# Skip, sum and gate products of the last mLSTM head: from GpSimd in three operations to VectorE in two

### What does this kernel compute?

```python
hs = h_f + h_b
mu = jnp.mean(hs, axis=-1, keepdims=True)
var = jnp.mean(jnp.square(hs - mu), axis=-1, keepdims=True)
hs = (hs - mu) * lax.rsqrt(var + LN_EPS)
hs = jnp.transpose(hs, (0, 2, 1, 3)).reshape(B, S, ML_W) * norm_g
y = ((hs + skip * xc) * jax.nn.silu(z)).astype(x.dtype)
```

### What was edited?

The GpSimd part of the stage is deleted. VectorE gets a function `finish(f)`, which for a tile does skip product and sum in one operation and the gate product in a second. It is called for tiles 0, 1 and 2 behind steps 7, 10 and 13 of the last head's loop, and for tile 3 behind the loop, ahead of `invert(LAST)`. The last product on GpSimd, of tile 4, goes to VectorE beside that of tile 5.

```diff
+    FINISH_AT = {7: 0, 10: 1, 13: 2}
...
+            def finish(f):
+                x = xcT[:, f, :]
+                dve.wait_ge(s["keys_ready"], 4 * ML_HEADS)
+                dve.wait_ge(s["vectors_loaded"], 32)
+                dve.wait_ge(s["scaled"], 2 * f + 2)
+                dve.scalar_tensor_tensor(out=x, in0=x, scalar=skip[:, f:f + 1], in1=scaled[:, f % 2, :], op0=ALU.mult, op1=ALU.add).then_inc(s["summed"], 1)
+                dve.wait_ge(s["summed"], f + 1)
+                dve.wait_ge(s["silu_done"], f + 1)
+                dve.tensor_tensor(x, x, zT[:, f, :], ALU.mult).then_inc(s["gated"], 1)
...
                     if h < LAST:
                         prepare(h + 1, u)
+                    elif u in FINISH_AT:
+                        finish(FINISH_AT[u])
             statistics(U * ML_HEADS - 1)
             variance(U * ML_HEADS - 2)
             variance(U * ML_HEADS - 1)
+            finish(EARLY_TILES - 1)
             invert(LAST)
             normalise(LAST, range(TILES))
...
-            dve.tensor_tensor(xcT[:, 5, :], xcT[:, 5, :], zT[:, 5, :], ALU.mult).then_inc(s["gated"], 1)
-
-        @block.gpsimd
-        def _(pool):
-            pool.wait_ge(s["vectors_loaded"], 32)
-            pool.wait_ge(s["keys_ready"], 4 * ML_HEADS)
-            for f in range(EARLY_TILES):
-                x = xcT[:, f, :]
-                pool.tensor_tensor(x, x, skip[:, f:f + 1].to_broadcast([P, SEQ]), ALU.mult).then_inc(s["pool_steps"], 1)
-                pool.wait_ge(s["pool_steps"], f + 1)
-                pool.wait_ge(s["scaled"], 2 * f + 2)
-                pool.tensor_tensor(x, x, scaled[:, f % 2, :], ALU.add).then_inc(s["summed"], 1)
-                pool.wait_ge(s["summed"], f + 1)
-                pool.wait_ge(s["silu_done"], f + 1)
-                pool.tensor_tensor(x, x, zT[:, f, :], ALU.mult).then_inc(s["gated"], 1)
-            pool.wait_ge(s["silu_done"], EARLY_TILES + 1)
-            pool.wait_ge(s["added"], 3)
-            pool.tensor_tensor(xcT[:, 4, :], xcT[:, 4, :], zT[:, 4, :], ALU.mult).then_inc(s["gated"], 1)
+            for f in (4, 5):
+                dve.tensor_tensor(xcT[:, f, :], xcT[:, f, :], zT[:, f, :], ALU.mult).then_inc(s["gated"], 1)
```

More of the change, by code:

```diff
@@ L2409, in heads @@
                "vectors_loaded", "z_loaded", "stats_ready", "variances_ready", "deviations_ready", "inverted", "normed", "turned", "scaled", "silu_done", "skipped",
-               "pool_steps", "summed", "added", "gated") as (block, s):
+               "summed", "added", "gated") as (block, s):
         emptied = {"qk": s["qk_copied"], "keys": s["keys_copied"], "spread": s["masked"], "raw": s["raw_copied"]}
```

### Where does the old version spend its time?

One profiled execution on the slowest core, in us unless ns is written; L12 is line 12 of the kernel. 1 busy time (PEld: TensorE's weight loads), 2 busy tenths in 40 slices (PEclk: granted clock), 3 DMA queues, 4 the chain that ended last, 5 costly groups with the idle time before them and its releaser, 6 DMA issues. The chain is left out here.

```text
span 3420.5 us, 50909 instructions
## 1 busy us (share of the span) xinstructions
PE 3172.5 (93%) x19659; PEld 2528.3 (74%) x19659; DVE 1906.2 (56%) x3561; ACT 1370.3 (40%) x2521; POOL 428.2 (13%) x326
## 2 busy tenths in 40 slices
PE   7998988999988989969799999799989989998999
PEld 6895566788866867857588888488855678885567
DVE  4535746756647735784756555724356543525654
ACT  2005851756653024542356556511344420133442
POOL 0100020423340000050124323100000000000000
PEclk9999999899999989989899999899999999999999
DMA  7517223868866310012568767510100220100012
GB/s 218 180 51 225 82 111 123 323 267 329 348 255 209 122 40 1 1 62 90 207 233 333 277 249 278 223 33 26 41 1 1 105 100 27 32 25 17 1 62 99
DMA packets 193079, 462.49 MB, mean 135 GB/s; under 512 B 44163, under 2 KB 119255, under 8 KB 184153
## 3 DMA queue, kind: packets, MB, share of 16 engines
q1 hardware_dynamic: 174425, 392.35, 32.0%
q0 software_dynamic: 18432, 67.12, 5.2%
HBM read 383.38 MB, written 73.33 MB: 134 GB/s over the span
## 5 line engine op out<-in xcount | busy, mean ns | idle before, releaser
L1790 PE MATMUL psum<-high_in,e_rowsT_high 128*128 128x256 f32 (+1 forms) x1080 | 330.0, 324 | 5.5 <-DVE e_rowsT_low L172 5.5
L1791 PE MATMUL psum<-high_in,e_rowsT_low 128*128 128x256 f32 (+1 forms) x1080 | 326.2, 320 | 0.0
L172 POOL TENSOR_TENSOR low_down<-w_down,high_out 128x1024 fp32r<-128x1024 f32 x64 | 211.4, 3321 | 292.8 <-ACT high_out L1868 292.8
L1790 PEld LDWEIGHTS psum<-high_in,e_rowsT_high 128*128 128x128 f32 x1080 | 206.5, 191 | 22.2 <-issue 6.0
L1791 PEld LDWEIGHTS psum<-high_in,e_rowsT_low 128*128 128x128 f32 x1080 | 206.8, 191 | 16.1
L3677 DVE CUSTOM_DVE_ANT_0 mla_probs<-psum,mla_mask 128x512 f32<-128x512 f32 (+2 forms) x192 | 96.9, 555 | 107.5 <-PE psum L3542 107.3
L172 DVE TENSOR_TENSOR low_gate<-w_gate,high_in 128x1024 fp32r<-128x1024 f32 x128 | 148.0, 1219 | 8.4 <-ACT high_in L1868 7.8
L172 DVE TENSOR_TENSOR low_up<-w_up,high_in 128x1024 fp32r<-128x1024 f32 x128 | 148.0, 1219 | 0.0
L1795 PE MATMUL psum<-low_up,e_rowsT_high 128*128 128x256 f32 x720 | 130.5, 283 | 0.0
L1868 ACT ACTIVATE high_in<-w_gate 128x1024 fp32r<-128x1024 f32 x128 | 124.8, 1057 | 6.6 <-issue 6.6
L1868 ACT ACTIVATE high_out<-w_down 128x1024 fp32r<-128x1024 f32 x128 | 124.8, 1053 | 2.9 <-DMA w_down<-in_exp_w_down 2.9
(11 more groups left out here) (600 smaller groups left out, 7748.7 us busy)
## 6 DMA issues: line engine op xcount, KB each, us to landing
w_gate<-in_exp_w_gate SPq DMA_DIRECT2D x32, 2048.0 KB, 8.1
w_up<-in_exp_w_up SPq DMA_DIRECT2D x32, 2048.0 KB, 13.4
w_down<-in_exp_w_down SPq DMA_DIRECT2D x32, 2048.0 KB, 19.9
ada<-in_ada_w SPq DMA_DIRECT2D x24, 1024.0 KB, 7.7
expert_rows<-e_out POOLq DMA_DIRECT2D x47, 512.0 KB, 7.0
expert_rows<-zero_row SPq DMA_DIRECT2D x33, 512.0 KB, 6.8
token_rows<-x SPq DMA_DIRECT2D x32, 512.0 KB, 2.6
x<-token_rows SPq DMA_DIRECT2D x24, 512.0 KB, 6.8
```

The source lines that it names most:

```text
L172: return eng.tensor_tensor(low, whole, high, ALU.subtract)
L1790: pe.matmul(dst, rows_high[:, k, :], w_high[:, k, cols], start=(k == 0), stop=False)
L1791: pe.matmul(dst, rows_low[:, k, :], w_high[:, k, cols], start=False, stop=False)
```

### How long did it take before?

| | |
|---|---|
| Time, median of 3 runs | 3419.43 us (3418.46 to 3422.23) |
| Time of the profiled execution | 3422.18 us |
| Its span | 3420.5 us |
| TensorE busy | 3172.5 us (93%) |
| VectorE busy | 1906.2 us (56%) |
| ScalarE busy | 1370.3 us (40%) |
| GpSimd busy | 428.2 us (13%) |
| Granted TensorE clock, mean | 0.962 |

### What did the forecast say?

VectorE was taken to bound the last head's loop, busy 36.04 of 37.50 us. The terms 15.7 - 10.4 + 0.2 gave 5.5 us, plus up to 1.1 us from an overlapping product; forecast 3413.5 us, range 3410.5 to 3418.0 us.

### Faster or slower?

About level: a run takes 0.23% less time than it did.

| | Before | After |
|---|---|---|
| Time, median of 14 runs each | 3419.59 us (3414.24 to 3425.28) | 3411.99 us (3407.50 to 3418.25) |
| Time of the profiled execution | 3422.18 us | 3415.24 us |
| Its span | 3420.5 us | 3413.6 us |
| VectorE busy, whole span | 1906.2 us | 1898.4 us |
| GpSimd busy, whole span | 428.2 us | 395.0 us |

The ratio is 0.9977, with a 95% interval of 0.9970 to 0.9985: 7.6 us faster, between 5.1 and 10.3 us. VectorE was given eight operations of 128x1024 more in the loop and behind it, and one of GpSimd's at the end, and was recorded as busy for less time.

The account below looks back on a forecast made before the run.

Parts of the forecast that it names:

- The long records are holds: Last head's loop: VectorE is held out while GpSimd works on the same memory, about 15.7 us of stretching, removed by the change.
- The rival: Long records are VectorE waiting in order for ScalarE or TensorE; about 10 us added, 3429 us; slower by over 0.2%: 0.06.
- What VectorE gets: Four tiles of two operations, about 2.6 us each: three in the last head's loop (7.8 us), one ahead of the inversion.
- The end of the stage: VectorE's product of 2.61 us becomes two of 1.2 us, a gain of 0.1 to 0.2 us.
- The product that overlaps the end of the head before: Removing the GpSimd product that overlaps the head before the last gives up to 1.1 us more.
- The path: VectorE sets the pace in the last head's loop, so all the added tile work lies on the path.
- Later stages move up as a whole: A barrier ends the stage, so the stages behind it should start earlier by the whole gain.

### Why was the prediction right, and the step of it that failed?

The kernel got 7.6 us faster (3419.6 to 3412.0 us). The main cause is that GpSimd's products had been holding VectorE out of the on-chip memory. They cost VectorE 15.5 us of the last head: with the products and ScalarE's wait for them left out, its busy time fell from 55.82 to 40.32 us for the same 138 operations. Doing the same work on VectorE costs about 10 us, so the move pays although it puts work on the engine that sets the pace.

The steps of the forecast, one by one:

- *The long records are holds.* It read 0.32 us operations with 2.05 us, and a pair of 0.65 us with 4.36 us, as VectorE held out by GpSimd, and put the sum at 15.7 us. Leaving the products out gave 15.5 us, and giving the changed kernel twelve products on a tile that nobody reads brought the long records back (2.05 and 4.92 us) and 17.9 us with them. The rival, by which the long records are VectorE waiting in order for ScalarE or TensorE and the change costs time (3429 us), would have left them in place when the products went.
- *What VectorE gets.* Forecast 2.6 us a tile, 10.4 us in all. Measured 1.27 and 1.22 us, about 2.5 us a tile and 10.0 us in all. Between the kernel without the products and the changed one the last head grows by 9.4 us, the shorter end included.
- *The end of the stage.* Forecast 0.1 to 0.2 us. From the first of the late sums to the last gate product it took 5.96 us before and 5.70 us after, 0.26 us less.
- *The product that overlaps the end of the head before.* Forecast up to 1.1 us. From the first product of the heads to the first state copy of the last head it was 161.45 us before and 160.52 us after: 0.93 us.
- *The path.* All of it was put on VectorE. From the numerator's sum of step 6 to the last gate product this held: 47.07 us before, 40.96 us after, 6.1 us less, and 6.6 us less in a second pair of profiles. What was missed lies ahead of it, in the first steps of the last head, which took 12.99 us before and 14.41 us after. VectorE waited there 2.4 us ahead of the numerator's sums, against 1.2 us, and the growth lies ahead of the first GpSimd product of the loop. TensorE's granted clock over these steps was 0.88 after and 1.00 before. A second profile of the kernel before had 0.78 and took 15.37 us, so such a loss comes without the change too. That the clock causes the waits was not tested by itself.
- *Later stages move up as a whole.* This step failed in the profiles. The next stage started 9.0 us earlier, but it gave 1.0 us back within its first 20 us: the granted clock there was 0.84 where it had been 0.90. At the end of the program 6.9 us were left, 3.4 us of which were there ahead of the stage. Two profiles of the kernel before drift from each other by as much behind the stage: one stood 1.7 us earlier than the other at the next stage and 3.0 us later at the end of the experts. So the loss behind the stage need not be the change's.

The sum was 5.5 us, and the forecast time of 3413.5 us adds a part of the overlapping product to it, 5.9 us in all. Where the change acts, the profiles give 6.1 and 6.6 us and 0.9 us for that product. The stage as a whole gave 5.6 us in one pair of profiles and 8.3 us in another; the whole program gave 7.6 us (5.1 to 10.3) in the first runs and 3.0 us by the medians (interval 0.3 to 7.9) in a second set of runs. The first measured median, 3411.99 us, lies in the forecast's range of 3410.5 to 3418.0 us. That the whole comes so near is in part luck, since the profiles differ by 3.4 us ahead of the stage and by 2.1 us behind it. By the forecast's own chances, faster by over 0.2% had 0.33 and within 0.2% had 0.61: the first runs (0.23%) fell in the less likely class, the second set (0.12%) in the other.

The Trainium skill, SBUF — State Buffer, section "Who interferes with whom", says that VectorE and GpSimd share one pair of ports as an exclusive lock, that a VectorE instruction with two inputs there contends with a GpSimd instruction that reads but not with one that only writes, and that the fast modes which instructions such as the scaling can enter contend with both. The runs agree with what it says of reading and writing: beside GpSimd's products both kinds were stretched (the two-input sum of 192 columns from 0.42 to 2.14 us, the scaling from 0.32 to 2.05 us), and beside fills only the one-input scaling and normalisation were (0.82 us, and 3.81 us for a pair of 0.66 us), while the two-input sum kept its 0.42 us. No trace shows in which mode an instruction ran.

Left open: how much of the whole's gain stays, between about 3 and 8 us, since the stages behind this one moved by 4.7 us between two profiles of the same kernel; and what sets TensorE's clock at the start of the last head. The kernel before had 1.00 there in one profile and 0.78 in another, the changed kernel 0.88 in both of its, so these profiles do not tie it to the change.

### What carries over to other kernels?

Where a record on VectorE is several times as long as the same operation elsewhere in the trace, and it ends when a GpSimd instruction ends, count the excess as that instruction's price; there is no idle time to show it. Here 24.5 us of GpSimd products beside a busy VectorE cost 15.5 us of VectorE's time, while VectorE could do that work in about 10 us, so the helper was dearer than VectorE doing the work itself. Before work is put on GpSimd beside VectorE, look at which of VectorE's operations are of the two kinds that were held here, those with two inputs and the scalings of one tile, and at whether GpSimd reads or only writes.

### What did the runs show of the hardware that was not expected?

- The smallest operations are held as long as others: a denominator step of one element a partition, 0.16 us alone, took up to 1.97 us beside GpSimd's products in the kernel before, and its 16 records made up 8.3 us of busy time.
- Back-to-back products hold one operation of VectorE after the other: with the products on a tile of GpSimd's own, six in a row of 2.4 us each, a pair of normalisations of 0.66 us took 4.92 us, about one product for each of the two.
- GpSimd is held in its turn: of the twelve products on its own tile, most took 2.35 us, but the one that met VectorE's gate product of a tile took 3.21 us.
- Filling is far cheaper for VectorE than multiplying: beside the changed kernel, 19.95 us of fills on GpSimd cost the last head 3.5 us, and 27.24 us of products cost it 17.9 us.
